# Decays of gated linear attention: own tokens as differences of running sums, other tokens' sums of one direction only

## The edit

The own tokens' log decays are now computed with features on the partitions (both directions of a head stacked), third row of `la`. VectorE takes a running sum along their 64 tokens with a scan, and gets each level's sums as differences of it (`sum_decays`, two heads at a time); `-|x|` gives the sign, and ScalarE exponentiates in place. The masks for this go. For the other 192 tokens the gate's input is masked by direction first (`z_mask`), so that one product gives each token the log decay of its one direction, and one set of sums (`sums`) replaces two. The order of ScalarE's second exponential and the staging of unit AQ is swapped. The masks in `late` shrink by 64 columns.

```diff
-        la, la_e = area.take(TT, 2, BQK), area.take(TT, 2, BQK)
-        side = la_e.rearrange("p t s n -> p (t s n)").rearrange("p (s t n) -> p s t n", s=2, t=TT)
+        la, la_e = ((area.take(TT + 1, BQK)) for _ in range(2))
+        la_sum = area.take(B_HEADS, TOK + 1)
+        area.at = 2 * KPS * NB // 2
+        la_to = la[:, TT, :].rearrange("p (h n) -> p h n", h=B_HEADS)
+        side = la_e[:, 0:TT, :]
...
             for tok in range(TT):
-                mm = pe.matmul(la_ps[:, tok, :], z_T[:, tok * P:(tok + 1) * P], gate_low, start=True, stop=True)
+                pe.matmul(la_ps[:, tok, :], z_T[:, tok * TOK:tok * TOK + P], gate_sel, start=True, stop=True)
+            for hd in range(B_HEADS):
+                mm = pe.matmul(la_ps[:, TT, hd * TOK:(hd + 1) * TOK], gate_low[:, hd * P:(hd + 1) * P], z_T[:, OWN:SEQ], start=True, stop=True)
             mm.then_inc(la_mm, 1)
...
-            def end_decays(heads):
-                for b, hd in enumerate(heads):
-                    for s in range(2):
-                        mm = pe.matmul(ed_ps[s * B_KEY:(s + 1) * B_KEY, b, :], la[OWN1:P, 1, s, hd * B_KEY:(hd + 1) * B_KEY], decay_m[:, s, :],
-                                       start=True, stop=True, tile_position=(OWN1, s * B_KEY))
-                mm.then_inc(ed_mm, 1)
...
-            end_decays((0, 1))
-            pe.matmul(side_ps[:, 0, 0, :], after_m, la[:, 0, 0, :], start=True, stop=False)
-            pe.matmul(side_ps[:, 0, 0, :], ones[0:OWN1, :], la[0:OWN1, 1, 0, :], start=False, stop=True)
-            pe.matmul(side_ps[:, 0, 1, :], after_m[0:OWN1], la[0:OWN1, 1, 0, :], start=True, stop=True)
-            pe.matmul(side_ps[:, 1, 0, :], before_m, la[:, 0, 1, :], start=True, stop=True)
-            pe.matmul(side_ps[:, 1, 1, :], ones[:, :], la[:, 0, 1, :], start=True, stop=False)
-            pe.matmul(side_ps[:, 1, 1, :], before_m, la[:, 1, 1, :], start=False, stop=True).then_inc(side_mm, 1)
+            for tok, n in enumerate((P, OWN1)):
+                pe.matmul(side_ps[0:n, tok, :], sums_m[:, tok * P:tok * P + n], la[:, 0, :], start=True, stop=False)
+                mm = pe.matmul(side_ps[0:n, tok, :], sums_rest_m[:, tok * P:tok * P + n], la[OWN1:P, 1, :], start=False, stop=True, tile_position=(OWN1, 0))
+            mm.then_inc(side_mm, 1)
             pe.wait_ge(bqk_ready, 1)
             unit(U_CB, own_h, range(0, 4))
-            pe.wait_ge(ed_ready, 1)
-            end_decays((2, 3))
             pe.wait_ge(side_ready, 1)
             gates(1, 0)
...
             def end_decays(i):
-                act.wait_ge(ed_mm, i + 1)
-                if i > 0:
-                    act.wait_ge(ed_used, i)
-                else:
-                    act.wait_ge(masks_used, 1)
-                nc.scalar.activation(ed.rearrange("p a e n -> p a (e n)"), ed_ps, ACT.Exp, scale=1.0 / TAU).then_inc(ed_ready, 1)
+                act.wait_ge(ed_summed, i + 1)
+                nc.scalar.activation(ed, ed, ACT.Exp, scale=1.0 / TAU).then_inc(ed_ready, 1)
             end_decays(0)
             act.wait_ge(side_mm, 1)
-            nc.scalar.activation(side, side_ps, ACT.Exp, scale=1.0 / TAU).then_inc(side_ready, 1)
-            end_decays(1)
+            for tok, n in enumerate((P, OWN1)):
+                ins = nc.scalar.activation(side[0:n, tok, :], side_ps[0:n, tok, :], ACT.Exp, scale=1.0 / TAU)
+            ins.then_inc(side_ready, 1)
             act.wait_ge(bqk_turned, 1)
             stage_out(U_AQ, rs_own)
+            end_decays(1)
             gate_activations(1)
             gate_root(1)
...
-            nc.vector.tensor_tensor(z_T[0:2 * RANK], z_ps, rs_all[0:2 * RANK, :], ALU.mult).then_inc(z_ready, 1)
+            own(nc.vector.tensor_tensor(z_T[0:2 * RANK], z_ps, rs_all[0:2 * RANK, :], ALU.mult))
+            nc.vector.tensor_tensor(z_T[:, 0:OWN], z_T[:, 0:OWN], z_mask, ALU.mult).then_inc(z_ready, 1)
...
-            flat = [v.rearrange("p t s n -> p t (s n)") for v in (la, la_e)]
-            own(nc.vector.tensor_scalar(flat[0], la_ps, 0.0, None, ALU.min))
-            nc.vector.scalar_tensor_tensor(out=flat[1], in0=flat[0], scalar=2.0, in1=la_ps, op0=ALU.mult, op1=ALU.subtract).then_inc(la_abs, 1)
+            own(nc.vector.tensor_scalar(la, la_ps, 0.0, None, ALU.min))
+            nc.vector.scalar_tensor_tensor(out=la_e, in0=la, scalar=2.0, in1=la_ps, op0=ALU.mult, op1=ALU.subtract).then_inc(la_abs, 1)
+            nc.vector.memset(la_sum[:, :, 0:1], 0.0)
             dve.wait_ge(la_ln, 1)
-            nc.vector.tensor_tensor(flat[0], flat[0], flat[1], ALU.subtract).then_inc(la_ready, 1)
+            nc.vector.tensor_tensor(la, la, la_e, ALU.subtract).then_inc(la_ready, 1)
+            dve.wait_ge(la_ready, 1)
+            for hd in range(B_HEADS):
+                ins = nc.vector.tensor_tensor_scan(la_sum[:, hd, 1:], ones[:, 0:TOK], la_to[:, hd, :], 0.0, ALU.mult, ALU.add)
+            own(ins)
+            nc.vector.tensor_copy(la_to[0:B_KEY], la_sum[0:B_KEY, :, 1:])
+            own(nc.vector.tensor_copy(la_to[B_KEY:P], la_sum[B_KEY:P, :, 0:TOK]))
...
+            def sum_decays(i):
+                heads = slice(HALF * i, HALF * (i + 1))
+                for lv in range(LEVELS):
+                    n = 2 << lv
+                    up_to, middle = la_to[:, heads].rearrange("p h (b n) -> p h b n", n=n), la_sum[:, heads, n // 2:TOK:n]
+                    nc.vector.tensor_tensor(ed[:, :, lv, :].rearrange("p h (b n) -> p h b n", n=n), up_to, middle.unsqueeze(3).to_broadcast([P, HALF, TOK // n, n]), ALU.subtract)
+                nc.vector.tensor_copy(ed[0:B_KEY, :, LEVELS, :], la_to[0:B_KEY, heads])
+                own(nc.vector.tensor_tensor(ed[B_KEY:P, :, LEVELS, :], la_to[B_KEY:P, heads], la_sum[B_KEY:P, heads, TOK:].to_broadcast([B_KEY, HALF, TOK]), ALU.subtract))
+                nc.vector.scalar_tensor_tensor(out=ed, in0=ed, scalar=-1.0, in1=ed, op0=ALU.mult, op1=ALU.min).then_inc(ed_summed, 1)
+            sum_decays(0)
...
             take_decays(0)
+            dve.wait_ge(ed_used, 1)
+            sum_decays(1)
             dve.wait_ge(side_ready, 1)
             dve.wait_ge(bk_ready, 1)
             for s in range(2):
-                for tok in range(TT):
+                for tok, n in enumerate((P, OWN1)):
                     at = LATE["tok_side"][0] + TT * s + tok
                     ins = nc.vector.scalar_tensor_tensor(
-                        out=k_tilde[:, tok, :, s * B_KEY:(s + 1) * B_KEY], in0=side[:, s, tok, :].rearrange("p (h n) -> p h n", h=B_HEADS),
-                        scalar=late[:, at:at + 1], in1=k_tok[:, tok, :].rearrange("p (h n) -> p h n", h=B_HEADS), op0=ALU.mult, op1=ALU.mult)
+                        out=k_tilde[0:n, tok, :, s * B_KEY:(s + 1) * B_KEY], in0=side[0:n, tok, :].rearrange("p (h n) -> p h n", h=B_HEADS),
+                        scalar=late[0:n, at:at + 1], in1=k_tok[0:n, tok, :].rearrange("p (h n) -> p h n", h=B_HEADS), op0=ALU.mult, op1=ALU.mult)
             ins.then_inc(ktilde_ready, 1)
```

More of the change, by code:

```diff
@@ L45 @@
 REL = SEQ + TOK - 1
-REL_AT = 2 * BQK
+SEL_AT = 2 * BQK
+Z_MASK_AT = SEL_AT + BQK
+REL_AT = Z_MASK_AT + OWN
+SUMS_AT = ENTRIES * TOK
+Z_ROWS = 2 * RANK + 2
+assert REL_AT + A_HEADS + REL <= 3 * ENTRIES * TOK
 COL_AQ, COL_AK, COL_BQ, COL_BV, COL_BG, COL_Z, COL_CX, COL_CY = 0, 1024, 1536, 2048, 2560, 3072, 3104, 3616
@@ L61 @@
                            ("conv_b", 4), ("edge_first", EDGES), ("edge_last", EDGES), ("lru_ba", 8), ("lru_bx", 8)))
-N_LATE = _columns(LATE, (("low", 3 * ENTRIES * TOK), ("fold", 2 * RANK), ("after", P), ("before", P), ("ident", P), ("both", P), ("tok_side", 2 * TT),
+N_LATE = _columns(LATE, (("low", 3 * ENTRIES * TOK), ("fold", 2 * RANK), ("sums", OWN), ("ident", P), ("both", P), ("tok_side", 2 * TT),
                          ("gla_norm", 4), ("sink", A_ROWS), ("band", SEQ), ("norm_mem", KC), ("norm_x_pre", KC), ("norm_ff_pre", KC)))
-N_MASKS = 3 * ENTRIES * TOK + 2 * RANK + 2 * P
+N_MASKS = 3 * ENTRIES * TOK + 2 * RANK + OWN
 def weight_slots():
@@ L146, in worker_constants @@
     i, j = np.arange(P)[:, None], np.arange(P)[None, :]
-    c["ident"], c["after"], c["before"], c["both"] = i == j, i > j, i < j, i % TOK == j % TOK
+    c["ident"], c["both"] = i == j, i % TOK == j % TOK
+    u, v = np.arange(OWN)[:, None], np.arange(OWN)[None, :]
+    before, after = before[:OWN], after[:OWN]
+    sums = (before[:, None] & before[None, :] & (u > v)) | (after[:, None] & after[None, :] & (u < v))
+    c["sums"], c["sums_rest"] = sums[:P], sums[P:]
+    c["z_mask"] = np.stack(RANK * [before] + RANK * [after] + [before, after])
     c["fold"] = i % (2 * RANK) == np.arange(2 * RANK)[None, :]
     t, u = np.arange(TOK)[None, :], np.arange(TOK)[:, None]
-    decay, pair = np.zeros((2, ENTRIES, TOK, TOK)), np.zeros((ENTRIES, TOK, TOK))
+    pair = np.zeros((ENTRIES, TOK, TOK))
     is_query = np.zeros((P, ENTRIES, TOK))
@@ L153, in worker_constants @@
         s = 1 << lv
-        upper, bound = (t & s) > 0, t // (2 * s) * (2 * s) + s
```

(66 more changed lines are left out.)

## The computation

```python
la_f = heads(jax.nn.log_sigmoid(zf @ w2f + b2f) / GATE_TAU, B_KEY_DIM)
la_b = heads(jax.nn.log_sigmoid(zb @ w2b + b2b) / GATE_TAU, B_KEY_DIM)
o_f = gla_chunked(qh, kh, vh, la_f, True)
o_b = flip(gla_chunked(flip(qh), flip(kh), flip(vh), flip(la_b), False))
...
# in gla_chunked
b = jnp.cumsum(log_a, axis=3)
diff = b[:, :, :, :, None, :] - b[:, :, :, None, :, :]
decay = jnp.where(m3, jnp.exp(jnp.where(m3, diff, 0.0)), 0.0)
attn = jnp.einsum('bhnid,bhnjd,bhnijd->bhnij', q, k, decay)
...
o = o + jnp.einsum('bhncd,bhnde->bhnce', q * jnp.exp(b), s_prev)
```

## Baseline

| | before |
|---|---|
| time, median of 3 runs | 660.61 us (660.02 to 661.94) |
| the profiled execution's own time | 661.92 us |
| its span, slowest core | 660.0 us |
| PE (TensorE matmul) busy | 594.3 us, 90% |
| DVE (VectorE) busy | 109.9 us, 17% |
| ACT (ScalarE) busy | 90.5 us, 14% |
| DMA | 262.36 MB, mean 398 GB/s |
| chain that ended last | PE 67%, DMA 28% |

### Profiler output for the unedited kernel

How to read it: one execution, slowest core, us unless ns; L and a number is a source line. 1 busy time by engine, 2 the same in 40 slices (tenths; PEclk the granted TensorE clock), 3 DMA queues, 4 the chain that set the end, 5 groups by cost and what they waited for, 6 DMA issues and landing times.

```text
span 659.9 us, 6411 instructions; the slowest of 8 cores (603.6 to 660.0 us)
## 1 busy us (share of the span) xinstructions
PE 594.3 (90%) x2822; PEld 275.1 (42%) x2822; DVE 109.9 (17%) x194; ACT 90.5 (14%) x153; POOL 6.0 (1%) x16
## 2 busy tenths in 40 slices
PE   8999999999998999999998999998778687777865
PEld 6778344588433334475533333332122222222222
DVE  5382736301303001121100100000000000000001
ACT  2115545111306021100001100000000000000000
POOL 0010000000000000000000000000000000000000
PEclk9999999999999999999999799999999999999999
DMA  7999992998799999999999999999999999999993
GB/s 313 423 420 374 421 421 104 422 419 312 276 399 420 422 421 421 420 420 421 417 406 429 428 427 428 428 428 427 429 427 428 427 429 428 429 427 427 428 424 134
DMA packets 28155, 262.36 MB, mean 398 GB/s; under 512 B 3160, under 2 KB 3168, under 8 KB 5088
## 3 DMA queue, kind: packets, MB, share of 16 engines
q1 hardware_dynamic: 27072, 257.23, 93.5%
q0 software_dynamic: 1056, 4.73, 1.8%
HBM read 261.41 MB, written 0.53 MB: 397 GB/s over the span
## 4 chain that ended last, share of the span: by engine, by line
PE 67%; DMA 28%; another core or an unknown queue 2%; ACT 2%; DVE 0%; issue 0%; POOLq 0%; DVEq 0%; POOL 0%
PE ps L538 28%; DMA ring<-in_doubles 21%; PE ps L547 11%; DMA h_all<-in_doubles 7%; PE ps L581 4%; PE ps L648 4%; PE ps L847 2%; PE ps L830 2%; PE ps L711 2%; PE ps L634 2%; PE ps L713 2%; PE ps L560 1%; PE ps L641 1%; PE ps L781 1%; PE ps L622 1%
## 5 line engine op out<-in xcount | busy, mean ns | idle before, releaser
L547 PE MATMUL ps<-ring,gla_area 128*64 128x512 f32 x440 | 99.1, 596 | 13.3 <-DMA ring<-in_doubles 9.7
L538 PE MATMUL ps<-ring,h 128*64 128x512 f32 x400 | 92.8, 607 | 13.9 <-DMA ring<-in_doubles 13.7
L538 PE MATMUL ps<-ring,gla_area 128*64 128x512 f32 x272 | 61.9, 597 | 6.1 <-DMA ring<-in_doubles 5.4
L547 PEld LDWEIGHTS ps<-ring,gla_area 128*64 128x64 f32 x440 | 30.8, 137 | 75.2 <-issue 53.7
L538 PEld LDWEIGHTS ps<-ring,h 128*64 128x64 f32 x400 | 28.7, 139 | 72.5 <-issue 61.3
L1425 DVE TENSOR_SCALAR stage<-ps,stat 128x512 f32<-128x512 f32 x8 | 6.0, 750 | 241.7 <-PE ps L538 241.7
L1137 ACT ACTIVATE gla_area<-ps 128x512 f32<-128x512 f32 x8 | 4.8, 598 | 253.3 <-PE ps L560 253.3
L538 PEld LDWEIGHTS ps<-ring,gla_area 128*64 128x64 f32 x272 | 19.1, 136 | 41.3 <-issue 36.2
L538 PE MATMUL ps<-gla_area,h 128*64 128x512 f32 x128 | 29.1, 596 | 4.9 <-DMA gla_area<-in_doubles 4.9
L538 PE MATMUL ps<-ring,h_all 128*64 128x512 f32 x128 | 28.1, 595 | 0.0
L648 PE MATMUL ps<-ring,h_all 128*128 128x512 f32 x64 | 27.8, 592 | 0.0
(11 more groups left out here) (243 smaller groups left out, 518.7 us busy)
## 6 DMA issues: line engine op xcount, KB each, us to landing
ring<-in_doubles SPq DMA_DIRECT2D x40, 2048.0 KB, 47.9
ring<-in_w_in SPq DMA_DIRECT2D x31, 1024.0 KB, 13.5
gla_area<-in_doubles SPq DMA_DIRECT2D x12, 2048.0 KB, 46.7
ring<-in_xv SPq DMA_DIRECT2D x13, 1024.0 KB, 20.7
ring<-in_w_out SPq DMA_DIRECT2D x12, 1024.0 KB, 13.7
ring<-in_xq SPq DMA_DIRECT2D x12, 1024.0 KB, 11.2
ring<-in_xk SPq DMA_DIRECT2D x12, 1024.0 KB, 18.7
h_all<-in_doubles SPq DMA_DIRECT2D x6, 2048.0 KB, 44.2
```

Of the source, the lines that this page charges most:

```text
L538: mm = pe.matmul(ps[c * TOK:(c + 1) * TOK, bank, :], rows(kk), slot(s)[:, HALF * kk + c, :], start=start and kk == 0, stop=stop and kk == ...
L547: mm = pe.matmul(ps[c * TOK:(c + 1) * TOK, Y_BANK[k] + b, :], rows, slot(s)[:, HALF * b + c, :], start=start, stop=stop, tile_position=(0, ...
```

## Forecast, written ahead of the run

TensorE bounds until about 200 us, then transfers whose start TensorE sets. Savings of 1.65 + 1.65 + 1.05 + 0.5 = 4.85 us, less 0.3, gave 4.5: 656.1 us predicted, between 653.8 and 659.6.

## On the chip

Change in run time: -0.26%.

| | before | after |
|---|---|---|
| time, median of 12 runs each | 661.11 us (660.02 to 661.94) | 659.70 us (658.25 to 660.20) |
| ratio, 95% interval | 1 | 0.9974 (0.9965 to 0.9983) |
| span of the profiled execution | 660.0 us | 657.7 us |
| PE busy | 594.3 us | 594.4 us |
| DVE busy | 109.9 us | 116.1 us |

The account below looks back on a forecast made before the run.

Parts of the forecast that it names:

- TensorE sets the time up to about 200 us and the end moves with it: Whole kernel: TensorE bounds until about 200 us, transfers after; what TensorE saves before then moves the whole rest forward.
- The products taken away on TensorE: On TensorE: decay products, sums and gate columns save 4.85 us, less 0.3 for new starts and weight loads: 4.5.
- The two groups of decay products: On TensorE: both groups of products for the own tokens' decays are removed, saving 1.65 us each.
- The sums for the other tokens: On TensorE: four products in place of six should take 2.1 us, saving 1.05.
- The gate products: On TensorE: columns fall from 1024 to 768, taking 0.5 us off 1.91.
- VectorE's added work: On VectorE: 3.4 us twice plus some 1.8 us of scans and copies, fitting without TensorE waiting.
- One group of differences: On VectorE, per pair of heads: eight small operations and one over 128x896, 3.4 us.
- the loads that wait for the backward recurrence: Loads of w_out, waiting for the recurrence's end at 111.87 us, which moves some 4 us earlier.
- The slow case of the forecast: VectorE's small strided differences cost two to three times their estimate, TensorE then waits: 664 us; any slower result 0.06.

## Review

### Why the prediction was off

**That TensorE sets the time up to about 200 us and the end moves with it: right.** The start of the first unit behind the mixer moved by 1.86 us on the mean of eight cores (207.79 to 205.93 us), the time of the slowest core by 1.3 to 1.4 us, and the mean span of the working cores by 2.2 us (658.4 to 656.2, over 14 and 22 executions). With the products of the state S over 128 rows again both moved further, by 4.1 us and 3.7 us.

**The products taken away on TensorE, forecast at 4.85 us less 0.3: nearly right.** The pair products, the next larger piece of this work, start 4.14 us earlier. The two groups of decay products gave their full 3.3 us. The sums for the other tokens gave 0.78 us and not 1.05, since each of the four left differs in shape from the one ahead of it (0.60 us a product, against a mean of 0.53 for the six before). The gate products gave nothing (1.91 us before, 1.90 after), where 0.5 was forecast by their columns: the four narrow ones of 64 columns cost 0.84 us, almost half of what the whole did, for a quarter of its columns.

**VectorE's added work off the path: right.** One group of differences took 2.85 us (3.4 forecast), and the loads that wait for the backward recurrence were issued 4.14 us earlier, as far as TensorE had moved. The slow case of the forecast, differences two to three times dearer, did not come.

**The step that failed: the sum had no term for the products of the state S.** The sum put them at nothing, without a reason. These products lie some 25 us behind the place that the change seems to be about. The change made the second of each head's two products contract 64 rows in place of 128, less work on paper, and the forecast passed over it. It is the main cause of the outcome. The eight products went from 1.78 us to 3.14 us and the piece behind them from 0.87 to 1.06, 1.55 us together, on all four working cores. With only that part taken back (both products over 128 rows, the upper 64 of the second multiplied by zeros) the changed kernel took 657.35 us in place of 659.78, a ratio to before of 0.9937 (0.9923 to 0.9952). That is 3.7 us under before, with 4.09 us taken off the products ahead of them. With only that part put into the kernel before, it took 663.10 us in place of 661.04, a ratio of 1.0036 (1.0022 to 1.0050). The cause is the change of shape between neighbours, not the number of rows: in the kernel before, sums of 256 columns took 0.43 us behind one of as many rows, with 64 rows as with 128, and 0.63 us behind one of another number.

**A second term that was missing: TensorE's clock.** The two kernels whose products of S took 3.14 us were slower by 2.1 and 2.4 us than the same kernels with them at 1.78 us, not by 1.55. In their profiles all 12 working cores had a stretch at the lower level of the clock (1.2 of 2.4 GHz) between 150 and 210 us; where S took 1.78 us, 4 of 11 cores had one. It costs 1.7 us (67.39 against 65.69 us from the start of S to the first unit behind the mixer, in the kernel before) where TensorE is busy throughout (near 150 us, right behind the eight small output products), and about 0.7 us near 201 us, where it has been idle for the norms (from the turns of the memory tokens to the next unit, 5.50 us on a core with it, 4.81 on one without). By these prices the eight cores of the changed kernel, five with it near 150 us and three near 201, lost 1.3 us on the mean, and the eight of the kernel before, two near 150 and one near 204, lost 0.5: a difference of 0.8 us. The Trainium skill, "TensorE: Matmul & The Clock Gate", Part 1, has the clock follow how busy TensorE was of late, and the number of products that run at the lower level at the start of a kernel vary between its runs. No run here takes the first apart; a variation between runs can be seen: the kernel before shows the stretch on one core of four in one profile and on two in another. That the slower products of S bring it about is likely and not shown. For it speak 12 of 12 cores against 4 of 11, and the mean granted clock of the executions: 0.9907 and 0.9903 in the kernels with S at 3.14 us, 0.9918 and 0.9921 in those with 1.78. What of those products' timing does it was not taken apart.

The account, on the mean of the eight working cores of two profiles of each kernel: the products of S start 4.20 us earlier (141.60 to 137.40 us). Their change of shape then costs 1.55 us and the clock 0.79, which leaves 1.86 us at the first unit behind the mixer. Why the slowest core's time fell by 1.4 us, less than that, was not followed up.

### What to carry to other kernels

Go through every product that a change touches, also those that it only makes smaller: a product whose contracted rows differ from those of the product ahead of it cost 0.14 to 0.20 us more here, each time, the one behind the changed group too, and zeros up to the neighbour's 128 rows cost TensorE nothing (S took 1.78 us with them). Where both shapes are needed, put those of one shape side by side if the accumulation allows it; that was not run here. And cutting one product of many columns into several of 64 columns can lose what the columns save: 768 columns in two products of 256 and four of 64 took 1.90 us here, 1024 in two of 512 took 1.91.

### What the runs showed of the hardware that was not expected

- The row count of a float32 product alone changed nothing (0.43 us for 256 columns at 64 and at 128 rows), its change against the neighbour 0.20 us. The eight output products, 64 columns each and of 128 and 64 rows in turn, take 0.36 us each behind the first, in every kernel here, against 0.22 for products of as many columns that all have 128 rows (L668 and L669 of the kernel before; all of these with 128 columns of weights):

```profile
63.24 0.22 PE ps L669 x2
63.47 0.22 PE ps L668 x2
```

- A drop of the clock to 1.2 GHz can come while TensorE shows no idle time: at 150 us on core 4 of the changed kernel, behind eight small products, TensorE was busy for all of the 3.00 us from 150 to 153 us at a granted clock of 0.69, and the four-record pieces of 0.86 us took up to 1.71 us.
